# Hybrid encoder layer: eight own tiles of the input projection multiplied in split form, beside other narrow products

## What was changed

The four GLA gate tiles and four stick query tiles move from narrow products 14 to 21 to narrow products 20 to 27. They are loaded as 512 rows by 512 columns rather than 2048 by 128, split into high and low part on ScalarE and VectorE, and multiplied with the core's own tokens stationary; a fold then adds the halves of the four tiles of a group. The PSUM bank of each narrow product comes from a table. The GLA gates multiply all four heads at once after the heads are done. The ring of wide slabs has two extra places fewer, and its early loads come later.

```diff
+SPLIT_GROUPS, LATE_OWN = ("glag", "sbq"), 14
     for n in range(4, narrows):
         stream.append(narrow[n])
-        if n < len(own):
-            stream.append(own[n])
+        if n < LATE_OWN or 20 <= n < 20 + len(own) - LATE_OWN:
+            stream.append(own[n if n < LATE_OWN else n - 20 + LATE_OWN])
...
+    for n in range(1, len(NARROW)):
+        shared = n <= LATE_OWN or 20 <= n <= 20 + len(SPLIT_AT)
+        BANK.append(1 if shared else 1 - BANK[-1])
+        BANK_BEHIND.append(max((m for m in range(n) if BANK[m] == BANK[n]), default=None))
...
-    EARLY_RING = {24: [("slab_mul", OWN_AT[-2] + 1), ("slab_mul", OWN_AT[-1] + 1)],
-                  26: [("heads_done", H_RET + NH + 1)] * 3,
-                  30: [("slab_mul", NARROW_AT[28] + 1), ("slab_mul", NARROW_AT[29] + 1), ("heads_done", H_SB + 3)]}
+    EARLY_RING = {26: [("heads_done", H_RET + NH + 1)] * 2,
+                  30: [("slab_mul", OWN_AT[-2] + 1), ("slab_mul", OWN_AT[-1] + 1), ("slab_mul", OWN_AT[-1] + 1),
+                       ("slab_mul", NARROW_AT[28] + 1), ("slab_mul", NARROW_AT[29] + 1), ("heads_done", H_SB + 3)]}
...
-    ALSO_AT = [KV_AT, PARTS_AT, RET_AT + 8192, RET_AT + 16384]
+    ALSO_AT = [KV_AT, PARTS_AT]
...
-    ALSO_FOR = {FIRST[VALUE] + RING: ("wide_used", FIRST[VALUE]), FIRST[VALUE] + RING + 1: ("scored", NH),
-                FIRST[VALUE] + RING + 5: ("attended", KT // 2), FIRST[VALUE] + RING + 6: ("attended", KT // 2)}
+    ALSO_FOR = {FIRST[VALUE] + RING: ("wide_used", FIRST[VALUE]), FIRST[VALUE] + RING + 1: ("scored", NH)}
...
                     if n == 0:
                         pe.wait_ge(on["act_ready"], k + 1)
+                    if k == 2:
+                        for g in SPLIT_GROUPS:
+                            if w == GROUP_LAST[g] + 1:
+                                group_fold(g)
...
+            def split_product(w, j):
+                at = SPLIT_AT.index(w)
+                for ready, part in (("own_hi", own_hi[:]), ("own_lo", own_lo[SLOT[w] - NARROW_RAW][:])):
+                    pe.wait_ge(on[ready], 2 * at + 2 if ready == "own_hi" else at + 1)
+                    for kk in range(4):
+                        k = 4 * j + kk
+                        last = mm(G[0][:], both_parts(own_st[:, at % 2, kk]), part[:, kk * GW:(kk + 1) * GW],
+                                  start=k == 0 and ready == "own_hi", stop=k == KT - 1 and ready == "own_lo")
+                last.then_inc(on["slab_mul"], 1)
+
+            def group_fold(g):
+                pe.wait_ge(on["own_copied"], SPLIT_GROUPS.index(g) + 1)
+                for i in range(GROUP_TILES[g]):
+                    last = mm(chunk(G[0], i), own_z[:, i * P:(i + 1) * P], fold_rows[:], start=True, stop=True)
+                last.then_inc(on["own_folded"], 1)
...
+            def split_own_hi(w):
+                at = SPLIT_AT.index(w)
+                act.wait_ge(raw_in[SLOT[w]], 16 * USES[w])
+                if at:
+                    act.wait_ge(on["slab_mul"], SPLIT_AT[at - 1] + 1)
+                else:
+                    act.wait_ge(on["heads_done"], H_DN + NH + 1)
+                k = 4 * STREAM[w][2]
+                fn(own_st[:, at % 2].rearrange("p k a t -> p a k t"), f32(act_parts[:, :, k:k + 4, OWN]), ACT.Copy).then_inc(
+                    on["own_hi"], 1)
+                fn(own_hi[:], own_slab(w), ACT.Copy).then_inc(on["own_hi"], 1)
+
+            def own_copy(g):
+                at = SPLIT_GROUPS.index(g)
+                act.wait_ge(on["slab_mul"], GROUP_LAST[g] + 1)
+                if at:
+                    act.wait_ge(on["own_folded"], at)
+                fn(own_z[:], G[0][:], ACT.Copy).then_inc(on["own_copied"], 1)
...
-                    y_out(Y_GLA + n, H_GLA + n, own[:, O_GLAG + n])
+                    y_out(Y_GLA + n, H_GLA + n)
...
+            def split_own_lo(w):
+                at = SPLIT_AT.index(w)
+                dve.wait_ge(on["own_hi"], 2 * at + 2)
+                tt(own_lo[SLOT[w] - NARROW_RAW][:], own_slab(w), f32(own_hi[:]), ALU.subtract).then_inc(on["own_lo"], 1)
...
+                for g in SPLIT_GROUPS:
+                    if w == GROUP_LAST[g] + 1:
+                        take_group(g)
                 if w < SLABS and STREAM[w][0] == "narrow" and STREAM[w][1] + 1 < len(NARROW):
                     split_lo(STREAM[w][1] + 1)
+                if w + 1 in SPLIT_AT:
+                    split_own_lo(w + 1)
+                if w == NARROW_AT[28]:
+                    dve.wait_ge(on["own_gated"], 1 + len(GATES))
+                    tt(y_own[:, Y_GLA:Y_GLA + NH], y_own[:, Y_GLA:Y_GLA + NH], own_tiles(O_GLAG), ALU.mult).then_inc(
+                        on["own_gated"], 1)
```

## What the kernel has to compute

```python
D_MODEL, SEQ, N_MEM, D_FF = 2048, 512, 256, 8192     # f32, one layer
h = rms_norm(x, ln_mix)
proj = h @ w_in                                       # split into the columns of four head groups
y_ret = silu(ret_g) * head_rms_norm(retention(ret_q, ret_k, ret_v), gains[0])
y_gla = silu(gla_g) * head_rms_norm(gla(gla_q, gla_k, gla_v, gla_log_gate), gains[1])
y_sb  = head_rms_norm(stick_breaking(sb_q, sb_k, sb_v), gains[2])
y_dn  = head_rms_norm(deltanet(dn_q, dn_k, dn_v, ...), gains[3]) * silu(dn_z)
x = x + concat(y_ret, y_gla, y_sb, y_dn) @ w_out
x = x + cross_attention(rms_norm(x, ln_cross), rms_norm(mem, ln_mem))
u = relu(rms_norm(x, ln_mlp) @ w_up)
x = x + (u * u) @ w_down
return rms_norm(x, ln_final)
```

## Baseline

| | |
|---|---|
| measured, median of 3 | 1240.69 us |
| profiled execution, its own time | 1237.82 us |
| its span, slowest core | 1236.1 us |
| TensorE (PE) busy | 1109.0 us, 90% |
| VectorE (DVE) busy | 810.3 us, 66% |
| ScalarE (ACT) busy | 637.5 us, 52% |
| low part of a 128x2048 slab, VectorE, mean | 2262 to 2287 ns |
| high part of a 128x2048 slab, ScalarE, mean | 1907 to 1909 ns |
| loads, 775 to 1236 us | 327 GB/s, engines 96% busy |

### Its profile

How to read it: one execution, slowest core, us unless ns; L and a number is a source line. 1 busy time by engine, 2 the same in 40 slices (tenths; PEclk the granted TensorE clock), 3 DMA queues, 4 the chain that set the end, 5 groups by cost and what they waited for, 6 DMA issues and landing times.

```text
span 1236.1 us, 15672 instructions; the slowest of 8 cores (1225.4 to 1236.1 us)
## 1 busy us (share of the span) xinstructions
PE 1109.0 (90%) x6574; PEld 873.9 (71%) x6574; DVE 810.3 (66%) x853; ACT 637.5 (52%) x657; POOL 39.1 (3%) x118
## 2 busy tenths in 40 slices
PE   5899999999999999999879899998988987767676
PEld 3688888888888888888657798666666655544444
DVE  4686546365533354424789775988988887777777
ACT  5532232223212332234777775787877776666665
POOL 6000000000000200000000000000000000000000
PEclk9799999999999999899889999989988989999998
DMA  8553233232332235217999995999999999999994
GB/s 259 171 202 112 97 136 107 99 137 73 134 137 94 77 136 171 69 68 220 295 349 329 343 341 195 321 343 342 330 340 337 335 338 341 334 346 341 337 341 174
DMA packets 45240, 285.83 MB, mean 231 GB/s; under 512 B 8929, under 2 KB 8945, under 8 KB 11122
## 3 DMA queue, kind: packets, MB, share of 16 engines
q1 hardware_dynamic: 42496, 282.17, 67.0%
q10 hardware_dynamic: 2674, 2.67, 0.8%
HBM read 284.29 MB, written 0.52 MB: 230 GB/s over the span
## 4 chain that ended last, share of the span: by engine, by line
PE 54%; DMA 20%; DVE 18%; ACT 5%; issue 1%; SPq 1%; DVEq 0%; POOLq 0%; ACTq 0%
DMA ring_raw<-in_w_mlp_down_dram 16%; DVE ring L2009 14%; PE slab_ps L626 10%; PE slab_ps L628 9%; PE slab_ps L627 9%; PE slab_ps L658 6%; DMA ring_raw<-in_w_mlp_up_dram 3%; PE mix_ps L1023 3%; ACT ring_hi L1407 3%; PE slab_ps L1033 2%; PE mix_ps L1020 2%; PE mix_ps L1033 1%; DMA w_raw<-in_w_first_dram 1%; PE mix_ps L1063 1%; PE slab_ps L1023 1%
## 5 line engine op out<-in xcount | busy, mean ns | idle before, releaser
L2009 DVE TENSOR_TENSOR ring<-ring_raw,ring_hi 128x2048 fp32r<-128x2048 f32 x207 | 465.9, 2287 | 77.4 <-ACT ring_hi L1407 76.9
L1407 ACT ACTIVATE ring_hi<-ring_raw 128x2048 fp32r<-128x2048 f32 (+1 forms) x209 | 394.9, 1907 | 102.8 <-DMA ring_raw<-in_w_mlp_down_dram 63.1
L626 PE MATMUL slab_ps<-act,w_hi 128*128 128x512 f32 (+1 forms) x496 | 213.7, 431 | 13.2 <-DVE act L1621 13.2
L628 PE MATMUL slab_ps<-act,w_lo 128*128 128x512 f32 (+1 forms) x496 | 197.1, 397 | 0.0
L627 PE MATMUL slab_ps<-act,w_hi 128*128 128x512 f32 (+1 forms) x496 | 196.7, 397 | 0.0
L1023 PE MATMUL mix_ps<-ring,st 128*128 128x512 f32 x400 | 126.1, 428 | 11.6 <-DVE ring L2009 8.9
L1020 PE MATMUL mix_ps<-ring_hi,st 128*128 128x512 f32 x400 | 121.6, 417 | 9.9 <-ACT ring_hi L1407 5.1
L626 PEld LDWEIGHTS slab_ps<-act,w_hi 128*128 128x128 f32 (+1 forms) x496 | 94.0, 190 | 35.8 <-issue 18.5
L1023 PEld LDWEIGHTS mix_ps<-ring,st 128*128 128x128 f32 x400 | 76.9, 202 | 47.4 <-DVE ring L2009 32.4
L628 PEld LDWEIGHTS slab_ps<-act,w_lo 128*128 128x128 f32 (+1 forms) x496 | 93.8, 189 | 22.9 <-issue 0.8
L627 PEld LDWEIGHTS slab_ps<-act,w_hi 128*128 128x128 f32 (+1 forms) x496 | 94.4, 190 | 16.3 <-issue 1.5
(11 more groups left out here) (397 smaller groups left out, 1308.6 us busy)
## 6 DMA issues: line engine op xcount, KB each, us to landing
ring_raw<-in_w_mlp_up_dram SPq DMA_DIRECT2D x64, 1024.0 KB, 25.6
ring_raw<-in_w_mlp_down_dram SPq DMA_DIRECT2D x64, 1024.0 KB, 33.8
w_raw<-in_w_first_dram SPq DMA_DIRECT2D x30, 1024.0 KB, 4.9
own_raw<-in_w_first_dram SPq DMA_DIRECT2D x26, 1024.0 KB, 5.6
ring_raw<-in_w_mix_out_dram SPq DMA_DIRECT2D x16, 1024.0 KB, 9.9
ring_raw<-in_w_cross_q_dram SPq DMA_DIRECT2D x16, 1024.0 KB, 15.9
ring_raw<-in_w_key_t_dram SPq DMA_DIRECT2D x16, 1024.0 KB, 13.8
ring_raw<-in_w_value_dram SPq DMA_DIRECT2D x16, 1024.0 KB, 11.4
```

The costliest lines, as they stand in the source:

```text
L626: mm(ps, wh, xh, start=first, stop=False)
L628: return mm(ps, wl, xh, start=False, stop=last)
L1407: fn(ring_hi[g % HI][:, lo:up], ring_raw[HOME[g]][:, lo:up], ACT.Copy).then_inc(on["wide_hi"], 1)
L2009: tt(ring[HOME[g]][:], ring_raw[HOME[g]][:], f32(ring_hi[g % HI][:]), ALU.subtract).then_inc(on["wide_lo"], 1)
```

## A guess before measuring

TensorE was taken to set the pace until the last narrow slab, then the wide slabs' loads. The terms -13.2 + 1.7 + 3 + 2.5 gave -6 us, so 1234.7 us, range 1226 to 1243.

## Measured

Slower: a run takes 0.98% more time than it did.

The changed kernel took 1251.8 us (median of 5 runs, 1248.83 to 1252.55); the kernel before, on the same chip, 1240.69 us. The ratio is 1.0098, 95% interval 1.008 to 1.0116: slower by about 12 us (11.1 us between the medians), where 6 us less was forecast. The ratios here are estimated from the runs in which no die was slowed, and are not the quotients of the printed medians, which hold every run.

The account below looks back on a forecast made before the run.

Parts of the forecast that it names:

- The saving on TensorE: Own tiles: split products take 1.84 us, not 3.49; eight save 13.2 us, two folds return 1.7, about 11.5 us gained.
- The charge of 3 us for the delayed GLA work: Narrow 24: fold wait, group scaling and extra subtraction ahead of the GLA chain, plus start of stick head; 3 us added.
- The loads of the narrow stage: Later early-ring loads in the narrow stage: said to fit where queues are mostly idle; no time charged.
- The ring places: After the cross-attention: two extra places gone cost at most 6.4 us of load room; 2.5 us charged.
- The strongest case for the other side: Eight slabs: added VectorE and ScalarE work stalls TensorE 1.5 us each, clock lower, 6.4 us lost; about 1247 us; slower 0.11.

## Afterwards

### Why the prediction was wrong

**The main cause.** The split of the own tiles put new work and a new load ahead of the heads' work (GLA above all) in the programs of VectorE and ScalarE, which run in order, and TensorE then stood idle and ran at half clock. With VectorE's work for the heads moved back to the front and the last own slab loaded before the narrow slab 29, and no other part of the change undone, the changed kernel went from a ratio of 1.0098 to 0.9971, about 16 us (each against the kernel before on the same chip), and was faster than before. That is more than the whole 12 us lost. From 430 to 560 us the trace then lists no wait of TensorE, and the slab of narrow 27 ran at the full clock on all eight cores, where the change had 6.8 to 10.2 us of it at half clock (a granted clock of 0.50).

**The saving on TensorE: right in kind and nearly in size.** The forecast was 1.65 us for each of eight tiles less two folds, about 11.5 us. A tile took 1.86 us instead of 3.49 us. With the stalls away (the heads' work first on VectorE, the last own slab loaded early) the narrow stream ended 7.4 us earlier on its last core (571.86 us instead of 579.22). Part of what is missing is clock and not work: on the cores that never fell to half clock from narrow 21 on (four before, five with the stalls away) the median end moved from 574.3 to 565.3 us, 9.1 us, and the edit of the load order took about 1.7 us at the start of the stream by shifting four other loads. That makes about 10.8 us, by estimate from these ends.

**The charge of 3 us for the delayed GLA work: far too small, and the step that failed.** The forecast saw that narrow 24 gets the fold wait, the group's scaling and one more subtraction in front of the GLA work, and priced their durations. The delay itself was priced about right: the pair operands came 12.2 us into the slab instead of 9. It left out what the wait does to the clock. TensorE started the slab at 448.46 and waited 2.4 us for the pair operands; it then ran at a granted clock of 0.50 in the window 464 to 468, and the 512-column products behind the pair products started every 0.43 us instead of 0.23. The slab took 27.74 us instead of 20.09, with 10.2 us at half clock instead of 3.4 (core 0). With the GLA work first on VectorE the wait was gone, the slab took 20.67 us on this core and 20.7 to 23.8 on all eight instead of 26.2 to 27.8, and the kernel was 9 us faster than the unaltered change (ratio 1.0022). Some 2 us of that lie in narrow 20, which the forecast did not charge at all: there the subtraction for the first split tile stood ahead of the retention head's keys, TensorE waited 2.2 us, and the slab took 17.5 us on six of eight cores; with the subtraction behind them the wait was 1.2 us, at the full clock, and the slab took 15.5. The Trainium skill, "TensorE: Matmul & The Clock Gate", in "Part 1: The HAM clock gate (the "warmup" mystery)", says that the array's clock has two levels, 1.2 and 2.4 GHz, set by how busy the array has been. By that the products behind a wait can run at half rate, and the granted clock of 0.50 agrees.

**The loads of the narrow stage: wrong.** The forecast called the queues mostly idle there and charged nothing for loads in that stage. The queues were idle (0 GB/s from 498 to 512 us on core 0), but the loads are issued in one order, and the last own slab stood behind the load of narrow 29, which waits for narrow 26. It was issued at 512.18 us, landed 8.3 us later, and held ScalarE for 6.2 us and TensorE for 5.1 us; the products behind ran at half clock. Before, the own slab with the same place in the order was used only at the end of its slab; the split needs it at the start, so the same order became late. With its load moved ahead of narrow 29 the slab of narrow 27, in which TensorE had stood idle, went from 22.41 to 14.28 us and the kernel to a ratio of 1.0050, 6 us for a term that the forecast had at nothing.

**The ring places: sized a little low.** The forecast charged 2.5 us. Taken away from the kernel before alone they cost 3.9 us (ratio 1.0032, interval 1.0016 to 1.0048); put back in the changed kernel they gave 3.5 us, and beside the other two edits 1.7 us, both within the intervals. With them the loads moved 341 to 348 GB/s from 800 to 850 us, without them 308 to 336 on all but one core.

**The strongest case for the other side: the right kind, in the wrong place.** It had stalls of 1.5 us in each of eight slabs, a lower clock and 6.4 us of lost load room, 1247 us. The stalls came in three slabs, narrow 20, 24 and 27 (2.2, 2.4 and 5.1 us of waiting on core 0), and 1251.8 us lies above it and above the range, whose upper end of 1243 us had no room for a stall that halves the clock.

**What stays open.** With the heads' work first, the early load and the two ring places back, the kernel is 5.3 us faster than before by the ratio, while its narrow stream ends 10.4 us earlier on core 0 and 7.1 us earlier on the last core. The slowest core decides, and cores 1 and 3 of that profile ended about 10 us behind most others at a mean clock of 0.957 and 0.955. The kernel before has such cores too: three of its eight end the narrow stream 2 to 6 us behind the rest. Why these cores and not others fell to half clock in the GLA products was not tried, nor was which of the works moved back on VectorE counts for most.

### What to carry to other kernels

Work that is moved to an engine with time to spare stands in that engine's program at a place: ask what waits behind it there, not only how busy the engine is. When an operand is needed at the start of a step instead of its end, move its load in the order of issue by that step. Price a wait of TensorE with the half-clock products that follow it; here a 2.4 us wait and the clock behind it lengthened one slab by 7.7 us, 2.7 us of it real work (a tile of 1.86 and a fold of 0.8 us). An order of loads that is changed by one key can move more loads than the one that is meant: here it moved five, and the other four cost about 1.7 us. And look at all cores before a step is put down to the program: the same slab took from 20.7 to 23.8 us on the cores of one run.

### What the runs showed of the hardware

The clock can fall without any wait. In the changed kernel with VectorE's work for the heads first, the early load and the ring places back, TensorE of core 3 was busy for all 5 us from 500 to 505 at a granted clock of 0.50, behind the pair products of the second GLA slab, which are small (64x64 outputs); core 0 ran the same program at 1.00 there, and the trace lists no wait of TensorE on either from 484 to 510 us. The kernel before differs between its cores in the same way: three of them spent 6.8 us of narrow 26 at half clock and the other five none; the only wait of TensorE there, on the three as on the others, is one of 0.3 us. The step of narrow 24 was 20.66 us on core 0 and 23.74 on core 3, so the time of the slowest core carries a difference that is not in the program.
